# Stick-breaking attention: the score matmuls of an even and an odd head issued together, alternating

### Which function is being tuned?

```python
q, k, v = qkv[:, :, 0], qkv[:, :, 1], qkv[:, :, 2]      # 16 heads x 64
for blk in range(s // BLOCK):                           # 2 blocks of 128 queries
    start = blk * BLOCK
    end = start + BLOCK
    z = einsum('bqhd,bkhd->bhqk', q[:, start:end], k[:, :end]) * scale
    strict = s_idx < t_idx
    log_beta = log_sigmoid(z)
    log_1mb = where(strict, log_sigmoid(-z), 0.0)
    after = cumsum(log_1mb, axis=3, reverse=True) - log_1mb
    att = where(strict, exp(log_beta + after), 0.0)
    outs.append(einsum('bhqk,bkhd->bqhd', att, v[:, :end]))
h = h + concatenate(outs, axis=1) @ w_out
```

### What was edited?

At an even slot the scores of heads n and n+1 are issued: first both matmuls of 256 columns, then both of 128 columns. Odd slots issue no scores. The wait at an even slot is now for VectorE's read of head n-1's scores (before: head n-2's), as bank 3 is overwritten there as well. The other engines' programs, and the rest of the slot, are as they were.

```diff
             def head_slot(n):
 
-                if n < H:
+                if n < H and n % 2 == 0:
                     if n >= 2:
-                        pe.wait_ge(s_zread, n - 1)
-                    z = bank[2 + n % 2]
-                    matmul(z[:, 0:T], head_part(b_kT, n, slice(0, P)), head_part(b_qT, n, slice(0, T)), start=True,
-                           stop=True)
-                    matmul(z[:, T:SEEN], head_part(b_kT, n, slice(P, T)), head_part(b_qT, n, slice(P, T)), start=True,
-                           stop=True).then_inc(s_z, 1)
+                        pe.wait_ge(s_zread, n)
+                    pair = (n, n + 1)
+                    for m in pair:
+                        matmul(bank[2 + m % 2][:, 0:T], head_part(b_kT, m, slice(0, P)),
+                               head_part(b_qT, m, slice(0, T)), start=True, stop=True)
+                    for m in pair:
+                        matmul(bank[2 + m % 2][:, T:SEEN], head_part(b_kT, m, slice(P, T)),
+                               head_part(b_qT, m, slice(P, T)), start=True, stop=True).then_inc(s_z, 1)
                 if 0 <= n - 1 < H:
```

### Where does the old version spend its time?

One profiled execution on the slowest core, in us unless ns is written; L12 is line 12 of the kernel. 1 busy time (PEld: TensorE's weight loads), 2 busy tenths in 40 slices (PEclk: granted clock), 3 DMA queues, 4 the chain that ended last, 5 costly groups with the idle time before them and its releaser, 6 DMA issues.

```text
span 1755.8 us, 25459 instructions
## 1 busy us (share of the span) xinstructions
PE 1725.8 (98%) x9837; PEld 1489.9 (85%) x9837; DVE 1284.9 (73%) x1095; ACT 1064.2 (61%) x983; POOL 57.5 (3%) x83
## 2 busy tenths in 40 slices
PE   8999999999999999999999999999999999999997
PEld 8999998799998988788888888888888888888885
DVE  5554454564554654589899898988988988998997
ACT  4443443444443555577777777777777777777775
POOL 0100000001110021000000000000000000000000
PEclk9999999999999999999999999999999999999998
DMA  9533333255555532289999999999999999999992
GB/s 336 168 121 121 121 121 120 73 192 184 177 191 191 172 118 97 85 305 361 338 359 374 333 365 359 343 365 333 371 362 341 366 362 340 359 369 338 361 364 93
DMA packets 254862, 458.67 MB, mean 261 GB/s; under 512 B 7072, under 2 KB 56256, under 8 KB 254800
## 3 DMA queue, kind: packets, MB, share of 16 engines
q1 hardware_dynamic: 254624, 457.22, 73.5%
q0 software_dynamic: 176, 0.56, 0.1%
HBM read 456.70 MB, written 1.05 MB: 261 GB/s over the span
## 4 chain that ended last, share of the span: by engine, by line
PE 96%; DVE 2%; ACT 1%; issue 1%; DMA 0%; SPq 0%; DVEq 0%; ACTq 0%
PE bank L1279 93%; PE bank L1707 1%; PE bank L1466 1%; ACT w_hi L497 0%; PE bank L1400 0%; DMA h<-in_x 0%; DVE a_s L944 0%; DVE nmax L949 0%; ACT a_pT L580 0%; DVE x_lo L864 0%; ACT a_s L570 0%; DVE w_lo L802 0%; ACT hn L504 0%; ACT x_hi L520 0%; DVE hn L856 0%
## 5 line engine op out<-in xcount | busy, mean ns | idle before, releaser
L802 DVE TENSOR_TENSOR w_lo<-raw,w_hi 128x2048 fp32r<-128x2048 f32 x435 | 994.9, 2291 | 277.8 <-ACT w_hi L497 274.3
L497 ACT ACTIVATE w_hi<-raw 128x2048 fp32r<-128x2048 f32 x435 | 833.4, 1918 | 386.8 <-PE bank L1279 386.8
L1279 PE MATMUL bank<-w_hi,g_hi 128*128 128x512 f32 x896 | 354.7, 396 | 1.5 <-DVE g_lo L1164 1.5
L1279 PE MATMUL bank<-w_lo,g_hi 128*128 128x512 f32 x896 | 349.4, 390 | 0.0
L1279 PE MATMUL bank<-w_hi,g_lo 128*128 128x512 f32 x896 | 349.2, 390 | 0.0
L1279 PE MATMUL bank<-x_hi,w_hi 128*128 128x256 f32 x960 | 274.4, 286 | 0.0
L1279 PE MATMUL bank<-x_hi,w_lo 128*128 128x256 f32 x960 | 271.7, 283 | 0.0
L1279 PE MATMUL bank<-x_lo,w_hi 128*128 128x256 f32 x960 | 271.7, 283 | 0.0
L1279 PEld LDWEIGHTS bank<-w_lo,g_hi 128*128 128x128 f32 x896 | 168.2, 188 | 36.2
L1279 PEld LDWEIGHTS bank<-w_hi,g_hi 128*128 128x128 f32 x896 | 168.3, 188 | 35.1 <-issue 1.6
L1279 PEld LDWEIGHTS bank<-w_hi,g_lo 128*128 128x128 f32 x896 | 168.4, 188 | 33.4
(11 more groups left out here) (194 smaller groups left out, 1652.3 us busy)
## 6 DMA issues: line engine op xcount, KB each, us to landing
raw<-in_moe_w_gate_up SPq DMA_DIRECT2D x224, 1024.0 KB, 5.9
raw<-in_moe_w_down SPq DMA_DIRECT2D x112, 1024.0 KB, 5.1
raw<-in_dil_w_in SPq DMA_DIRECT2D x36, 1024.0 KB, 5.0
raw<-in_ffn_w_gate_up SPq DMA_DIRECT2D x28, 1024.0 KB, 5.0
raw<-in_ffn_w_down SPq DMA_DIRECT2D x14, 1024.0 KB, 5.0
raw<-in_sb_w_qkv SPq DMA_DIRECT2D x12, 1024.0 KB, 4.9
raw<-in_dil_w_out SPq DMA_DIRECT2D x4, 1024.0 KB, 4.8
raw<-in_sb_w_out SPq DMA_DIRECT2D x4, 1024.0 KB, 5.0
```

What stands on the lines that cost most here:

```text
L497: nc.scalar.activation(w_hi[:, b], raw[:, a], ACT.Copy).then_inc(s_hi, c[s_hi].step())
L802: nc.vector.tensor_tensor(w_lo[:, b], raw[:, a], w_hi[:, b].bitcast(F32), ALU.subtract).then_inc(s_split, c[s_split].step())
L1279: return nc.tensor.matmul(*a, **k)
```

### How long did it take before?

| | |
|---|---|
| time, median of 3 | 1757.64 us |
| the profiled execution: time, span | 1757.59 us, 1755.8 us |
| TensorE matmul busy, whole span | 1725.8 us (98%) |
| 600 to 725 us (the stage): matmul busy | 123.25 of 125.00 us |
| the same stage: VectorE, ScalarE, GpSimd busy | 62.29, 60.89, 19.76 us |
| granted TensorE clock in the stage | 1.00 |
| TensorE's idle time from 600 to 730 us | 1.0 us "issue", 0.9 us for y_lo (L1069) |
| score passes of 256 columns (64x256) | 32, mean 427 ns |
| score passes of 128 columns (64x128) | 32, mean 270 ns |
| first and last start of a score pass | 610.2 and 715.1 us |
| slot 13's scores start; VectorE's copy of its z (L1059) | 700.76 us; 703.50 us + 0.55 us |
| slot 14's scores start | 708.81 us |

### Did it help?

Run time stayed within half a per cent, down by 0.41%.

The kernel after takes 1750.32 us (median of 5, from 1748.83 to 1750.66), the one before 1757.42 us in the same comparison (1756.12 to 1757.72). The ratio is 0.9959, 95% interval 0.9945 to 0.9974: 7.1 us, or 0.4%, faster. The times of each kernel fall into two groups some 1.6 us apart (1756.1 and 1757.6 us before, 1748.9 and 1750.5 us after), so medians can differ by that much alone; group against group the gain is 7.1 to 7.2 us.

What follows compares the result with a forecast made beforehand. TensorE was taken to bound the stage; 3.2 us from entries and exits plus 3.6 us from overlap made 6.8 us, 9 at most. Likeliest was partial overlap with both entries saved, 1751.5 us, range 1749.0 to 1756.3.

Steps and rivals of the forecast that it cites:

- a gain of 6.8 us: Whole stage: 3.2 us from dropped entries and exits plus 3.6 us from overlap, over 8 pairs.
- an overlap that is only partial: Score passes of a pair: partial overlap with both entries saved, called likeliest, at 1751.5 us.
- TensorE bounds the stage: This stage: TensorE busy 123.25 of 125 us, waiting only 1.9 us, so its queue's gains move the end.
- one head's scores cost 1.05 us: Score passes between projection matmuls: 0.66 us of work, about 0.2 us lost on entering and again on leaving.
- drops one entry and one exit: 64-row score passes of each pair: one entry and one exit fewer, 0.4 us, 3.2 us in 8 pairs.
- the overlap hides 0.45 us a pair: Score passes on both array halves, in order: about 0.87 us instead of 1.32, 3.6 us in all; likely, not shown.
- 9 at most: Whole stage: upper bound of the gain in us, with both heads fully side by side.
- moving the scores brings TensorE no wait: Slots: odd heads' scores come earlier, even ones' up to 0.6 us later, which nothing on TensorE waits for.
- The stricter wait before an even slot: Even slots: should be free, as head 13's scores were read at 704.05 and slot 14 begins at 708.81.
- The strongest counter-case: Score pairs: no overlap or shared entry, three inner switches lose 0.2 us each; 1.6 us slower; chance of slower 0.03.

### Why was the prediction right, and which of its steps missed?

The forecast was 1751.5 us, in a range from 1749.0 to 1756.3; the measured time is 1750.32 us, against 1757.42 us for the kernel before. The prediction's own terms add up to a gain of 6.8 us, which would be 1750.8 us; the forecast lies 0.7 us above that, as a margin for an overlap that is only partial, with no term for it.

The main cause of the outcome is that the score matmuls of an even head (partitions 0 to 63) and of an odd head (64 to 127) run at the same time on the two halves of the array. Eight passes take 0.92 us, as long as four took before. With both score sets put on the same half, all else as in the change, they take 1.57 us, and the kernel takes 1754.90 us, where the kernel before took 1757.54: about 4.6 us of the gain are overlap and 2.6 the grouping.

That TensorE bounds the stage, so that its time counts in full: right. ScalarE's last copy of the stage moved by 6.94 us, the span by 6.9, and the expert stage behind it, which streams its weights at about 355 GB/s, gave nothing back.

That one head's scores cost 1.05 us, of which 0.66 is work and 0.2 each is lost on entering and leaving the 64-row passes: right. With score matmuls of the same columns over all 128 partitions, one head in each slot, a head cost 0.66 us and the kernel before came down to 1751.75 us.

That a pair of heads issued together drops one entry and one exit, 0.4 us: right. The group of both heads' scores, put on one half, costs 1.70 us against 2.10 for two single heads.

That the overlap hides 0.45 us a pair, since passes begin in program order and need 0.87 us together: this step missed. They need 0.66 us, the work of one head; the group costs 1.05 us against 1.70 on one half, so 0.65 us a pair is hidden, 5.2 us in 8 pairs instead of 3.6. The two halves don't wait for each other: issued head by head, without alternating, the group takes 0.93 us and the kernel 1748.96 us, no slower than the change. Bank 2 and bank 3 are written at the same time at no visible cost. The upper bound of "9 at most" was also loose, since 8 pairs by 1.05 us is 8.4.

The Trainium skill says in "TensorE: Matmul & The Clock Gate", sections "The mechanism" and "Measured speedup vs the span model", that matmuls on different row groups start about 4 ns apart and overlap. The trace of the kernel with the change agrees on the overlap; the starts lie 7 ns apart. Its section "The mechanism" has all matmuls start in strict program order. The run that issues the scores head by head disagrees: the odd head's first 256-column pass started 522 ns before the even head's 128-column pass that stands ahead of it in the program, and here the measurement decides.

That moving the scores brings TensorE no wait: missed by a little. The stricter wait before an even slot was free, as forecast, and nothing came late. But odd slots lost the scores that had stood ahead of their running sums. In slot 1, only 4 us behind slot 0, TensorE now comes to the running sums of head 0 at 614.52, before GpSimd has masked them at 614.85; that slot saved 0.38 us instead of 1.05. The wait for ScalarE's copy of v ahead of slot 12 grew from 0.98 to 1.24 us. Together they cost about 0.9 of the possible 8.4 us. Another 0.2 us is missing where slots 13 and 15 lie between projection matmuls of 512 columns, and 0.3 us is a later start of the stage that the change didn't cause. So the term that was too small (by 1.6 us) and the waits that were overlooked (0.9 us) partly cancel: that the sum of 6.8 us came within 0.3 us of the 7.1 measured is in part luck. The forecast lay 1.2 us above the time.

The strongest counter-case, no overlap and a loss at each switch between halves, would have given 1759.2 us. Switches between the halves cost nothing: with three of them in its order, the group of both heads takes 0.92 us, what one head alone takes.

### What carries over to other kernels?

Where a matmul contracts over 64 rows and TensorE is the bound, put its neighbour on the other 64 partitions and into another bank (one bank for both was not tried) and issue both together; here the second was then free, and the order in the group didn't matter. Even a lone group of 64-row matmuls between full-height ones cost about 0.4 us beyond its columns here, so group such matmuls even where they can't overlap. And work that is taken out of a slot may have covered a wait for another engine: look at what TensorE comes to next.

### What did the runs show of the hardware?

The order of the program doesn't bind the two halves to each other. With the scores issued head by head, each half kept its own order: the first passes of the two heads started at 2 and 15 ns, while the even head's 128-column matmul, which the program has between them, started at 537 ns.

Going from full-height to 64-row passes and back costs 0.2 us each way (1.05 us for a group of 0.66 us of work), and no more for a longer group: 1.70 us for 1.32 us of work on one half. Full-height f32 passes between fp32r ones cost nothing beyond their columns (0.66 us). The height alone isn't it, though: the product with v takes 128 rows but weights only 64 columns wide, and behind it the next projection matmul ends 0.31 us later (642.61 to 642.92 in slot 5 after the change), where 0.12 us is its own rhythm. No run tells what the two forms have in common.
